# Moving the weight loads behind the query and key loads on the transfer queue of an attention loop

## The chip, the cores and the metric

The kernel runs on one core of a Trainium2 chip. The metric is device time in microseconds (us), the median of the runs shown. The engines are TensorE (PE; its weight loads are shown apart as PEld), VectorE (DVE), ScalarE (ACT), GpSimd (POOL) and SyncE (SP). SP computes nothing here: it works down a list of transfers, each of which may have to wait for a semaphore first, and what stands behind a waiting one waits as well. ACT issues some transfers too, between its own instructions.

## The reference

Two transformer blocks run one after the other on a sequence of 1024 tokens of width 1024, all in float32. The change touches the second block's attention and the matrix products beside it:

```
q, k, v: 16 heads of 64
s = (q k^T) / 8 - slope[h] * distance, masked to a union of three dilated windows
o = softmax-weighted v (the three dilations mixed by their denominators)
y_b = o * silu(b_gate)
y_a = gelu(a_u) * mixed(gelu(a_v)) * silu(a_gate)
merged = sigmoid(g_a) * (y_a @ w_proj_a) + sigmoid(g_b) * (y_b @ w_proj_b)
x = x + merged @ w_out
```

`a_gate`, `b_gate`, `g_a` and `g_b` are columns of `h @ w_in`, that is dense products of the normed input. The kernel computes them during the attention.

## The kernel before

Every dense product is made in units of 128 output columns. A unit reads one block of weights, 128x1024 numbers (512 KB), from memory into one of two buffers of `w_raw`. Each float32 number is then split into two rounded parts: ACT casts the block to `w_hi` (L1428, the step `w`), and POOL subtracts to get `w_lo` (L785). PE multiplies in three passes (L927, L928, L929), 48 matmuls for a unit. A buffer of `w_raw` may be loaded again when the split of the block that was in it is done: `load` waits for the count `w_lo` (L545).

The attention part handles 8 pairs of heads. For each pair J there are four stages, m = 0 to 3, and in each stage PE works through one dense unit, number 4J+m, in 16 groups of 3 matmuls. Between the groups it does steps of the attention: `s` score chunks, `t` transposes of probabilities, `o` products with v, `v` and `c` transposes of v. Stages 0 and 1 are the early and late part of the first head, 2 and 3 those of the second. What stands between which groups is written out in `PE_STEPS`; the order of ACT and DVE in a stage is written out in `ACT_STEPS` and `DVE_STEPS`. Each engine keeps strictly to its list. The lists of the stages with odd m begin, for ACT, with `w v0 v1 a O e4 e5 p0 e6 e7`, and for DVE with `v0 v1 r4 r5 r6 r7 r0 r1 l0 r2 r3`.

The steps that matter later:

- `w` (ACT, L1428) in stage m casts the weights of the following unit, 4J+m+1. So in stage 1 it casts unit 4J+2, and in stage 3 unit 4J+4.
- `v0 v1` (stage 1 only): ACT copies v out of the accumulators (L1958), DVE makes the lower parts (L2688). PE's second score chunk of stage 1, `s5` (L1266), waits for the first of these, because it writes where v stood.
- `O` (ACT, L1888) copies half of an attention result; `e` (ACT, L1861) are exponentials.
- `p0` (ACT, L1884) takes the upper part of turned probabilities, `l0` (DVE, L2635) the lower; PE's next transpose, `t1` (L1294), waits for `l0`.
- `classes` (POOL, L868 and L870) reorders the keys and queries of the head in stages 0 and 2. It comes behind the split of the stage's weights. It is the last reader of the raw query and key, so `load_qk` waits for it (L658 and L661).

SP's loop over the pairs holds, per pair, four weight loads (L546), two loads of query and key of a head (`load_qk`, four transfers of 256 KB, L661 and L662), the load of the next v (`load_v`, L667), the next slice of the other branch (`load_mixed`, L684), and twice `swap_stats`, an exchange of a few softmax numbers between partitions through memory (L671 to L679). `swap_stats(., 0)` waits for the last exponential of stage 1, `swap_stats(., 1)` for that of stage 3. `load_mixed` waits until the slice before has been stored (`sp_ya`), which ACT does in `store` (L1905), after POOL has multiplied it by its gate (`ya_up`, L885).

Of the kernel before, what the change touches and what calls it, by code (L numbers as in the profile page):

```python
# [36 lines left out]
PAIRS = HEADS // 2  # L37
# [15 lines left out]
U_ATT = V_DUO + 2 * V_DUOS  # L53
# [9 lines left out]
def where(c):  # L63

    if c < 2:
        return 1 - c
    if U_GU <= c < U_DOWN:
        tile, up = (c - U_GU) // 2, (c - U_GU) % 2
        return 33 + 2 * tile + up + 8 * (tile // 8)
    if U_DOWN <= c < U_W:  # L70
        n, m = (c - U_DOWN) // 8, (c - U_DOWN) % 8
        return (49, 73, 93)[n] + m
    if U_W <= c < V_DUO:
        return W_QKV + c - U_W
    if V_DUO <= c < U_ATT:
        q, s = (c - V_DUO) // 2, (c - V_DUO) % 2
        if is_av(q):
            return W_AV + av_tile(q) + s
        if is_au(q):
            return W_AU + au_tile(q) + s  # L80
        return W_QKV + qkv_tile(q) + s
    return c
# [94 lines left out]
def steps_before(m):  # L177

    return 12 * (m // 2) + 4 * (m % 2)
# [73 lines left out]
def two_blocks(nc, xT, weights, vecs, gate_up, mix_w, mix_b, dist, logm, ident, out):  # L253
# [5 lines left out]
    with ctx:  # L259
# [281 lines left out]
        def _(sp):  # L541
            def load(u):

                if u.c >= 2:
                    sp.wait_ge(w_lo, u.count(-1))  # L545
                sp.dma_start(WR[:, u.slot].rearrange("p k c -> p (k c)"),  # L546
                             weights[where(u.c) if u.reg is None else u.count()]).then_inc(w_raw[u.slot], 16)
# [106 lines left out]
            def load_qk(j, h, first):  # L654

                if not first:
                    sp.wait_ge(q_lo, 4 * j + 2 * h)
                    sp.wait_ge(k_lo, 4 * j + 2 * h)  # L658
                for t, sm, c in ((Q2, q_in, 0), (K2, k_in, 1)):
                    src = d_qkv[3 * j + c, h * DH:(h + 1) * DH, :]  # L660
                    sp.dma_start(t[0:DH], src).then_inc(sm, 16)  # L661
                    sp.dma_start(t[DH:P], src).then_inc(sm, 16)  # L662

            def load_v(j, first):
                if not first:
                    sp.wait_ge(vt_step, 5 * j)
                sp.dma_start(VT[:], d_qkv[3 * j + 2]).then_inc(v_in, 16)  # L667

            def swap_stats(pair, h):

                sp.wait_ge(ttr, pair.count(24, steps_before(2 * h + 1) + 8))  # L671
                sp.wait_ge(ex, pair.count(24, steps_before(2 * h + 1) + 8))
                for side in range(2):
                    sp.dma_start(d_stat[side], LATE[:, 0, 8 * side:8 * side + 8]).then_inc(stat_moved, 16)
                sp.wait_ge(stat_moved, pair.count(224, 112 * h + 32))
                sp.dma_start(LATE[:, 1, 8:16].rearrange("p (b t) -> p b t", t=2),
                             d_stat[0].rearrange("(b a) (r t) -> (a r) b t", b=4, t=2)).then_inc(stat_moved, 16)
                for b in range(4):
                    sp.dma_start(LATE[32 * b:32 * b + 32, 1, 0:8].rearrange("a (r t) -> a r t", t=2),  # L679
                                 d_stat[1].rearrange("(a r) (b t) -> b a r t", r=4, t=2)[b]).then_inc(stat_moved, 16)  # L680

            def load_mixed(j):
                sp.wait_ge(sp_ya, 16 * j + 16)
                sp.dma_start(MXL[:], d_mix[j + 1]).then_inc(mx_in, 16)  # L684
# [25 lines left out]
            for n in (2, 3):  # L710
                sp.wait_ge(sp_mx[n], 32)
            with sp.Fori(0, PAIRS - 1) as j:
                load(Unit(U_ATT + 2, j, 4))
                load(Unit(U_ATT + 3, j, 4))
                load_qk(j, 1, False)
                swap_stats(Pair(0, j), 0)
                load(Unit(U_ATT + 4, j, 4))
                load_v(j + 1, False)
                load(Unit(U_ATT + 5, j, 4))
                load_mixed(j)  # L720
                load_qk(j + 1, 0, False)
                swap_stats(Pair(0, j), 1)
            load(Unit(U_ATT + 4 * (PAIRS - 1) + 2))
            load(Unit(U_ATT + 4 * (PAIRS - 1) + 3))
            load_qk(PAIRS - 1, 1, False)
            swap_stats(Pair(PAIRS - 1), 0)
            load(Unit(U_ATT + 4 * (PAIRS - 1) + 4))
            load(Unit(U_ATT + 4 * (PAIRS - 1) + 5))
# [175 lines left out]
        def _(pe):  # L904
# [267 lines left out]
            for n, tiles in enumerate(DOWN_TILES):  # L1172
                of = [kept(8 * n + k) for k in range(tiles)]
                his, los = [h for h, _ in of], [x for _, x in of]
                unit(Unit(U_DOWN + 8 * n), H=his, L=los, nk=tiles, ready=(m_ready, 8 * n),
                     banks=None if n else ([(joined, 4 * DUOS)], [(evac, U_DOWN)]))
                for m in range(1, 8):
                    unit(Unit(U_DOWN + 8 * n + m), H=his, L=los, nk=tiles)
# [241 lines left out]
        def _(act):  # L1420
# [479 lines left out]

            def store(pair, m):

                if m == 1:
                    act.wait_ge(ya_up, pair.count(1, 1))
                    act.dma_start(d_ya[pair.index()], MXL[:]).then_inc(sp_ya, 16)  # L1905
                elif m >= 2:
                    act.wait_ge(evac, pair.unit(m).count(1))
                    act.dma_start((d_ga, d_gb)[m - 2][pair.index()], GAB[:, m - 2]).then_inc(sp_t[m - 2], 16)
# [14 lines left out]
            def stage(pair, m, before=None, done=None, head=True):  # L1923
                if m == 1 and not done:
                    act.wait_ge(sp_mx[3], 32)
                for kind, n in steps(ACT_STEPS[m % 2], bool(before), bool(done), head, m):
# [6 lines left out]
                    elif kind == "O":  # L1933
                        o_part(*done)
                    elif kind == "q":
                        head_q(*after(pair, m))
                    elif kind == "k":
                        act.wait_ge(s_ready, pair.count(24, steps_before(m) + 4))
                        head_k(*after(pair, m))
                    elif kind == "K":  # L1940
                        class_keys(pair, m // 2)
                    elif kind == "j":
                        late_normed(*before, n)
                    elif kind == "x":
                        exp_gaps(*before)
                    elif kind == "w":
                        split(pair.unit(m).plus(1))
                    elif kind == "a":
                        gate(*before)
                    elif kind == "d":  # L1950
                        store(*before)
                    elif kind == "y" and m == 1:
                        store_y(done[0])
                    elif kind in "vc":
                        if kind == "v" and n == 0 and done:
                            act.wait_ge(pv, pair.count(16, 0))
                        act.wait_ge(vt_step, pair.count(5, n + (1 if kind == "v" else 4)))
                        act.copy((VHL if kind == "v" else VCL)[:, :, 4 * n:4 * n + 4, 0:DH].rearrange("p h b d -> p b h d"),  # L1958
                                 PA[:, n].rearrange("p (b h d) -> p b h d", h=2, d=DH)).then_inc(v_hi, 1)
# [4 lines left out]
            for kind, k in steps(ACT_REST):  # L1964
                if kind == "O":
                    o_part(final, 2)
                elif kind == "p":
                    p_hi(final, 3, k)
                elif kind == "w":
                    split(Unit(U_PA + 1))  # L1970
                elif kind == "x":
                    exp_gaps(final, 3)
                elif kind == "j":
                    late_normed(final, 3, k)
                elif kind == "a":
                    gate(final, 3)
                    store(final, 3)
                elif kind == "X":
                    gated_hi(k)
# [890 lines left out]
```

## Time and profile before

| | |
|---|---|
| runs, median (lowest to highest) | 2341.3 us (2339.34 to 2341.39) |
| profiled execution | 2341.3 us, span 2339.3 us |
| PE busy | 99% of the span |
| DVE, ACT, POOL busy | 56%, 39%, 39% |
| granted TensorE clock, mean | 0.999 |
| traffic of memory | 102 GB/s over the span |
| loads of weights | 163 of 512 KB each, median 3.6 us to landing |
| attention stages | from about 1499 to 2055 us of the span |

The busy share of PE says that nearly any pause of PE lengthens the kernel. A row of the timeline gives the start in the span, the duration, engine and line, the operation, what is written and read, the count of merged instructions, and in brackets how long the engine had been idle before and who released it. "To landing" is the time from the issue of a transfer until its data are in place.

### The profile page before, as it was taken

What the parts mean: (1) busy time and instruction counts of PE and PEld (TensorE: products, weight loads), DVE (VectorE), ACT (ScalarE), POOL (GpSimd) and SP (SyncE); (2) the same over time, 40 slices, a digit from 0 to 9 for tenths busy, and PEclk for the clock granted to TensorE, in tenths of its full rate; (3) what the DMA queues carried; (4) which work ended last, traced back from release to release, by engine and by line L of the source; (5) the groups of instructions that cost most, each with busy time, mean ns of one, the idle gap of its engine ahead of it and who ended that gap; (6) DMA issues with size and microseconds to landing.
All of it is one profiled execution on the core that took longest, in us unless ns stands there. A gap on an engine that the chain in (4) does not pass through costs nothing.

```text
span 2339.3 us, 30937 instructions
## 1 busy us (share of the span) xinstructions
PE 2306.3 (99%) x11190; PEld 1921.2 (82%) x11190; DVE 1313.9 (56%) x1815; ACT 903.3 (39%) x1452; POOL 910.4 (39%) x589
## 2 busy tenths in 40 slices
PE   9999999999999999999999999999999999999999
PEld 7888888888888878888888888888888888878887
DVE  6445764854444442246845444677887787842435
ACT  5422323233323331233344223556666656631112
POOL 4322222255555533332555555533443343423322
PEclk9999999999999999999999999999999999999999
DMA  4111222242222243222322323433333333253233
GB/s 167 64 46 37 92 89 99 82 153 81 81 81 81 82 163 107 81 99 111 115 77 73 111 101 109 162 102 115 100 107 102 97 116 109 91 189 126 91 116 117
DMA packets 93970, 240.99 MB, mean 103 GB/s; under 512 B 30928, under 2 KB 35504, under 8 KB 93744
## 3 DMA queue, kind: packets, MB, share of 16 engines
q1 hardware_dynamic: 77504, 183.50, 24.0%
q10 hardware_dynamic: 16368, 56.15, 6.1%
q8 instruction: 66, 1.08, 0.2%
q14 instruction: 32, 0.26, 0.0%
HBM read 179.18 MB, written 60.42 MB: 102 GB/s over the span
## 4 chain that ended last, share of the span: by engine, by line
PE 89%; DVE 5%; issue 4%; DMA 1%; ACT 0%; SPq 0%; DVEq 0%; ACTq 0%
PE dense L927 17%; PE dense L928 17%; PE dense L929 17%; PE dense L1119 9%; PE dense L1121 9%; PE dense L1120 9%; DVE att_p_late L2623 1%; PE aux L1266 1%; PE aux L1311 1%; PE aux L1267 1%; DVE att_p_split L2635 1%; PE aux L1318 1%; PE aux L1208 1%; PE aux L1073 1%; PE aux L1294 1%
## 5 line engine op out<-in xcount | busy, mean ns | idle before, releaser
L785 POOL TENSOR_TENSOR w_lo<-w_raw,w_hi 128x512 fp32r<-128x512 f32 x246 | 376.9, 1553 | 966.6 <-ACT w_hi L1428 957.6
L927 PE MATMUL dense<-x_hi,w_hi 128*128 128x512 f32 x1424 | 570.5, 401 | 0.7 <-DVE x_lo L2063 0.7
L929 PE MATMUL dense<-x_hi,w_lo 128*128 128x512 f32 x1424 | 557.1, 391 | 0.0
L928 PE MATMUL dense<-x_lo,w_hi 128*128 128x512 f32 x1424 | 557.0, 391 | 0.0
L1428 ACT CAST w_hi<-w_raw 128x1024 fp32r<-128x1024 f32 x121 | 127.0, 1050 | 543.8 <-PE dense L929 532.0
L841 POOL TENSOR_TENSOR w_lo<-w_sums,w_hi 128x512 fp32r<-128x512 f32 x144 | 230.1, 1607 | 229.0 <-ACT w_hi L1594 228.9
L929 PEld LDWEIGHTS dense<-x_hi,w_lo 128*128 128x128 f32 x1424 | 267.8, 188 | 57.9
L927 PEld LDWEIGHTS dense<-x_hi,w_hi 128*128 128x128 f32 x1424 | 268.7, 189 | 46.7 <-issue 1.2
L928 PEld LDWEIGHTS dense<-x_lo,w_hi 128*128 128x128 f32 x1424 | 268.8, 189 | 43.3
L1119 PE MATMUL dense<-x_hi,w_hi 128*128 128x512 f32 x576 | 226.0, 392 | 1.1 <-DVE work L2395 0.9
L1120 PE MATMUL dense<-x_lo,w_hi 128*128 128x512 f32 x576 | 224.5, 390 | 0.0
L1121 PE MATMUL dense<-x_hi,w_lo 128*128 128x512 f32 x576 | 224.5, 390 | 0.0
L1594 ACT CAST w_hi<-w_sums 128x512 fp32r<-128x512 f32 x144 | 89.1, 620 | 238.5 <-DVE w_sums L2329 169.2
L1119 PE MATMUL dense<-x_sums_split,w_hi 128*128 128x512 f32 x432 | 168.4, 390 | 0.0
L1121 PE MATMUL dense<-x_sums_split,w_lo 128*128 128x512 f32 x432 | 168.4, 390 | 0.0
L1120 PE MATMUL dense<-x_sums_split,w_hi 128*128 128x512 f32 x432 | 168.3, 390 | 0.0
L927 PE MATMUL dense<-work_split,w_hi 128*128 128x512 f32 x352 | 137.4, 390 | 1.6 <-DVE work_split L2345 1.5
L929 PE MATMUL dense<-work_split,w_lo 128*128 128x512 f32 x352 | 137.2, 390 | 0.0
L928 PE MATMUL dense<-work_split,w_hi 128*128 128x512 f32 x352 | 137.1, 390 | 0.0
L2287 DVE TENSOR_TENSOR residual<-dense,residual 128x1024 f32<-128x1024 f32 x32 | 39.2, 1225 | 169.2 <-PE dense L929 169.2
L1119 PEld LDWEIGHTS dense<-x_hi,w_hi 128*128 128x128 f32 x576 | 108.2, 188 | 23.6 <-DVE work L2395 1.3
L1121 PEld LDWEIGHTS dense<-x_hi,w_lo 128*128 128x128 f32 x576 | 108.2, 188 | 22.4
(330 smaller groups left out, 3971.0 us busy)
## 6 DMA issues: line engine op xcount, KB each, us to landing
w_raw<-weights SPq DMA_DIRECT2D x163, 512.0 KB, 3.6
w_raw_b<-weights SPq DMA_DIRECT2D x34, 512.0 KB, 4.4
kept_qkv<-work ACTq DMA_DIRECT2D x24, 512.0 KB, 3.1
kept_m<-work ACTq DMA_DIRECT2D x22, 512.0 KB, 2.6
work<-kept_m SPq DMA_DIRECT2D x22, 512.0 KB, 3.4
residual<-xT SPq DMA_DIRECT2D x16, 512.0 KB, 6.9
kept_x<-residual ACTq DMA_DIRECT2D x16, 512.0 KB, 2.6
att_q<-kept_qkv SPq DMA_DIRECT2D x32, 256.0 KB, 3.9
```

What stands on the lines that cost most here:

```text
L785: last = pool.tensor_tensor(WL[:, u.slot, at4], WR[:, u.slot, at4], WH[:, u.slot, at4].bitcast(f32), ALU.subtract)
L841: pool.tensor_tensor(WL[:, h // 2, at4], quarter(p, i), WH[:, h // 2, at4].bitcast(f32), ALU.subtract).then_inc(*((d_lo, 1) if i < 6 else ...
L927: pe.matmul(dst, WH[:, u.slot, k], hi, start=(k == 0), stop=False)
L928: pe.matmul(dst, WH[:, u.slot, k], lo, start=False, stop=False)
L929: last = pe.matmul(dst, WL[:, u.slot, k], hi, start=False, stop=(k == nk - 1))
L1073: last = pe.matmul(PA[:, 2 + c // 8, c % 8 * CHUNK:(c % 8 + 1) * CHUNK], VS[h][:, c], SC[:, h % 2, c // 2, c % 2 * CHUNK:(c % 2 + 1) * CHUNK],
L1119: pe.matmul(bank(b), wh, hi[:, j], start=(first and j == 0), stop=False, skip_group_check=True)
L1120: pe.matmul(bank(b), wh, lo[:, j], start=False, stop=False, skip_group_check=True)
L1121: last = pe.matmul(bank(b), wl, hi[:, j], start=False, stop=(j == 3), skip_group_check=True)
L1428: act.copy(WH[:, u.slot], WR[:, u.slot]).then_inc(w_hi, 1)
L1594: act.copy(WH[:, h // 2, 4 * (h % 2):4 * (h % 2) + 4], quarter(p, i)).then_inc(*((d_hi, 1) if i < 6 else (w_hi, 2)))
L2287: dve.tensor_tensor(XR[:, k], PD[:, u.slot], XR[:, k], ALU.add).then_inc(evac, 1)
```

## The change

SP's loop is put in another order. In each turn of the loop the query and key of the pair's second head are loaded ahead of the first two blocks of weights instead of behind them. The next two blocks of weights, which stood right behind the first exchange and behind the load of v, now both stand behind the load of the next pair's query and key. The last pair's code, outside of the loop, is changed in the same way at its first load. On ACT the store of the other branch's slice is issued at the end of stage 1 instead of in stage 2.

```diff
             with sp.Fori(0, PAIRS - 1) as j:
+                load_qk(j, 1, False)
                 load(Unit(U_ATT + 2, j, 4))
                 load(Unit(U_ATT + 3, j, 4))
-                load_qk(j, 1, False)
                 swap_stats(Pair(0, j), 0)
-                load(Unit(U_ATT + 4, j, 4))
                 load_v(j + 1, False)
-                load(Unit(U_ATT + 5, j, 4))
                 load_mixed(j)
                 load_qk(j + 1, 0, False)
+                load(Unit(U_ATT + 4, j, 4))
+                load(Unit(U_ATT + 5, j, 4))
                 swap_stats(Pair(0, j), 1)
+            load_qk(PAIRS - 1, 1, False)
             load(Unit(U_ATT + 4 * (PAIRS - 1) + 2))
             load(Unit(U_ATT + 4 * (PAIRS - 1) + 3))
-            load_qk(PAIRS - 1, 1, False)
...
             def store(pair, m):
 
-                if m == 1:
+                if m == 0:
                     act.wait_ge(ya_up, pair.count(1, 1))
                     act.dma_start(d_ya[pair.index()], MXL[:]).then_inc(sp_ya, 16)
```

SP's list at the head of the loop, before the change (`w_raw` is the weight buffer, `att_q` and `att_k` the query and key; ISA rows are waits and counter work):

```order
L546 ISA
L546 DMA w_raw<-weights 128x1024
L546 ISA
L546 DMA w_raw<-weights 128x1024
L657 REGISTER_ALU
L661 ISA
L661 DMA att_q<-kept_qkv 64x1024
L662 DMA att_q<-kept_qkv 64x1024
L661 ISA
L661 DMA att_k<-kept_qkv 64x1024
L662 DMA att_k<-kept_qkv 64x1024
L671 ISA
```

And with the change:

```order
L661 ISA
L661 DMA att_q<-kept_qkv 64x1024
L662 DMA att_q<-kept_qkv 64x1024
L661 ISA
L661 DMA att_k<-kept_qkv 64x1024
L662 DMA att_k<-kept_qkv 64x1024
L545 REGISTER_ALU
L546 ISA
L546 DMA w_raw<-weights 128x1024
L546 ISA
L546 DMA w_raw<-weights 128x1024
L671 ISA
```

The two weight loads, units 4J+2 and 4J+3, have moved behind the four transfers of query and key and behind their waits.

SP further on in the same turn, behind the first exchange (one piece of the difference; `att_v` is v, the rows of L683 and L684 belong to the slice of the other branch):

```order
-L546 ISA
-L546 DMA w_raw<-weights 128x1024
 L666 ISA
 L667 ISA
 L667 DMA att_v<-kept_qkv 128x1024
-L546 ISA
-L546 DMA w_raw<-weights 128x1024
 L683 ISA
 L684 ISA
```

The loads of units 4J+4 and 4J+5 leave this place. They come back behind the query and key of the next pair, ahead of the second exchange (L671 on):

```order
 L661 DMA att_k<-kept_qkv 64x1024
 L662 DMA att_k<-kept_qkv 64x1024
+L546 ISA
+L546 DMA w_raw<-weights 128x1024
+L546 ISA
+L546 DMA w_raw<-weights 128x1024
 L671 REGISTER_ALU
 L674 DMA kept_stats<-late_stats 128x8 x2
```

Nothing but the exchange stands between them and the end of the turn. On ACT, at the end of the first stage 1 (`kept_ya<-att_mixed` is the store, `att_v_classes` the step `c0`):

```order
 L1716 CAST att_k_hi<-att_k 128x1024
 L1958 CAST att_v_classes<-aux 128x4x2x64
+L1905 DMA kept_ya<-att_mixed 128x1024
 L530 UNCONDITIONAL_BRANCH
 L530 ISA
```

The store is now the last instruction of stage 1; it stood behind three compute steps of stage 2. PE, DVE and POOL keep their orders.

## Rows read from the trace of the kernel before

**Rows 1.** Waits of PE in the attention stretch, longest: engine, line, who released it, total, times, longest.

```profile
PE aux L1311 <- DVE att_p_split L2635: 9.4, 8, 1.4
```

**Rows 2.** Waits of SP in the same stretch, the one before query and key.

```profile
SPq L658 <- POOL att_k_lo_classes L868: 30.9, 15, 2.6
```

**Rows 3.** SP in order of time, one pair of heads: start, duration, what.

```profile
1633.10 10.39 SPq L546 DMA_DIRECT2D w_raw<-weights  x2
...
1647.19 0.55 SPq L661 DMA_DIRECT2D att_q<-kept_qkv  x1
...
1649.15 0.55 SPq L662 DMA_DIRECT2D att_k<-kept_qkv  x1
...
1667.20 0.42 SPq L546 DMA_DIRECT2D w_raw<-weights  x1
...
1684.78 0.55 SPq L661 DMA_DIRECT2D att_q<-kept_qkv  x1
...
1686.74 0.55 SPq L662 DMA_DIRECT2D att_k<-kept_qkv  x1
```

**Rows 4.** Time to landing of query, key, and of two weight blocks in a row.

```profile
DMA to landing us min/median/max: 3.5/3.7/4.0
...
DMA to landing us min/median/max: 4.4/4.6/4.9
...
L546 SPq DMA_DIRECT2D w_raw<-weights x2: 342/342/342, 1506.5 to 1507.1; - x2
...
DMA to landing us min/median/max: 3.4/3.7/4.1
```

**Rows 5.** ACT in order of time, stage 1 and stage 3.

```profile
1651.02 1.05 ACT L1428 CAST w_hi<-w_raw 128x1024 fp32r<-128x1024 f32 x1
1652.62 1.07 ACT L1958 CAST att_v_split<-aux 128x512 fp32r<-128x512 f32 x2 [0.55 <-PE aux L1228]
...
1687.26 1.05 ACT L1428 CAST w_hi<-w_raw 128x1024 fp32r<-128x1024 f32 x1
...
1690.91 0.51 ACT L1861 ACTIVATE att_p_late<-att_p_late,late_stats 128x256 f32<-128x256 f32 x1 [0.33 <-DVE late_stats L2581]
...
1691.54 0.59 ACT L1884 CAST att_p_split<-aux 128x512 fp32r<-128x512 f32 x1
```

**Rows 6.** DVE in order of time, stage 1 and stage 3.

```profile
1653.23 1.29 DVE L2688 TENSOR_TENSOR att_v_split<-aux,att_v_split 128x512 fp32r<-128x512 f32 x2 [0.71 <-ACT att_v_split L1958]
...
1694.27 0.69 DVE L2635 TENSOR_TENSOR att_p_split<-aux,att_p_split 128x512 fp32r<-128x512 f32 x1
```

**Rows 7.** PE in order of time, stage 1 and stage 3.

```profile
1654.48 0.28 PE L1266 MATMUL aux<-att_k_hi,att_q_split 128*128 128x256 f32 x1
...
1695.43 0.49 PE L1294 MATMUL aux<-identity,att_p_early 128*128 128x128 f32 x3
```

**Rows 8.** The first pair, in order of time: ACT, SP, PE.

```profile
1512.53 1.05 ACT L1428 CAST w_hi<-w_raw 128x1024 fp32r<-128x1024 f32 x1 [0.92 <-PE dense L929]
...
1513.64 0.55 SPq L662 DMA_DIRECT2D att_k<-kept_qkv  x1
...
1514.92 0.39 PE L1266 MATMUL aux<-att_k_hi,att_q_split 128*128 128x256 f32 x1
```

**Rows 9.** POOL's gate product and ACT's first copy of stage 2.

```profile
1667.54 3.37 POOL L885 TENSOR_TENSOR att_mixed<-att_mixed,att_a_gate 128x1024 f32<-128x1024 f32 x1
...
1670.01 0.58 ACT L1888 COPY att_o_half<-aux 64x512 f32<-64x512 f32 x1
```

**Rows 10.** Just behind the attention: a wait of PE, then stretches (PE, PEld, DVE, ACT, POOL busy; clock; DMA).

```profile
PE aux L1287 <- DVE att_p_late L2623: 2.7, 2, 2.3
...
2060.00:2062.00 2.00, 0.12 (x1) 0.12 (x2) 2.00 (x3) 0.83 (x1) 1.67 (x2) 0.92 1.02 418
2062.00:2064.00 2.00, 2.00 (x7) 1.78 (x8) 1.94 (x5) 0.97 (x2) 0.00 (x0) 0.50 0.65 254
2064.00:2066.00 2.00, 2.00 (x12) 1.69 (x10) 1.52 (x2) 1.53 (x2) 0.00 (x0) 0.73 0.31 125
```

## The prediction

> **What bounds the kernel now.** I read the page's busy shares first: PE is the only engine near its limit, and the attention is where it has gaps. Next came the waits of PE inside the attention stretch. The largest is 9.4 us over 8 pauses, behind DVE, and no wait of PE there is released by a transfer [rows 1]. So the loads are hidden before the change, and the most that another order of them could win is a share of small pauses. The question is what they cost if they come later. I therefore asked the timeline of SP for one pair, then that of ACT, since ACT's cast is the first user of a weight block.
>
> SP waits ahead of the query and key of each head, 15 times, for POOL's `classes` [rows 2]. Of the four weight loads of a pair, those of units 4J+2 and 4J+4 matter. Before the change the first of them goes out at 1633.1, and ACT casts it at 1651.0, 18 us later [rows 3, 5]. The second goes out at 1667.2 and is cast at 1687.3, 20 us later [rows 3, 5]. Query and key go out between: the first head's four transfers from 1684.8 to 1686.7, the second head's from 1647.2 to 1649.2 [rows 3].
>
> **The change part by part.**
>
> *Weights of unit 4J+2, behind query and key (8 times).* The four transfers cannot go out before 1647.19, because SP waits there for POOL, not for its own list. The weights follow at about 1649.7, which is 1649.15 and the 0.55 us of the last issue [rows 3]. That is 1.3 us ahead of the cast at 1651.02. The four transfers share one queue with them. The first lands at 1647.19 + 3.5 = 1650.7, the last at 1649.15 + 4.9 = 1654.05 [rows 3, 4]: three blocks of 256 KB in 3.35 us, or 2.2 us for the 512 KB of a weight block. Two weight blocks issued 0.6 us apart land 0.6 + 4.1 - 3.4 = 1.3 us apart [rows 4]. I take 1.7, between the two, and keep both as ends. The weights are there at 1654.05 + 1.7 = 1655.75, and the cast starts 4.7 us late.
>
> ACT is strictly in order, so `v0 v1 a O e4` all stand behind the cast. How much of 4.7 us reaches PE? From the start of the cast the shortest chain is 1.0 us of cast, 0.6 us until DVE can start on v (1652.62 to 1653.23), 0.65 us for the first of its two halves [rows 5, 6], and then `s5`: 2.3 us with the hand-overs. Before the change `s5` started 1654.48 - 1651.02 = 3.5 us after the cast [rows 5, 7]. So 1.2 us is covered, 0.55 us of it ACT's own wait in front of v [rows 5], and PE stands for 3.5 us. Seven of these are 24.5 us.
>
> *The first of the eight is dearer.* In stage 1 of the first pair the last key transfer goes out at 1513.64, after the cast at 1512.53 had begun [rows 8]. Weights there at 1513.64 + 4.9 + 1.7 = 1520.2, 7.7 us late. `s5` stood 2.4 us behind the cast, so only 0.1 us is covered: 7.6 us.
>
> *Weights of unit 4J+4, behind the next pair's query and key (7 times).* SP reaches them at 1687.3, when the cast wants to start (1687.26) [rows 3, 5]. By the same step they land at 1686.74 + 4.9 + 1.7 = 1693.3, 6.1 us late. Stage 3 has no v, so DVE and PE go on by themselves until they want `l0` and `t1`. The cover is in three pieces. On ACT between cast and `p0` some 0.6 us was waiting, 0.33 of it in the row of the exponential ahead. `p0` ended at 1692.13 and `l0` began at 1694.27, 2.1 us. `l0` ended at 1694.96 and `t1` began at 1695.43, 0.5 us [rows 5 to 7]. Together 3.2 us, so PE stands for 2.9 us; seven times 20.3 us.
>
> *The other two weight loads* (units 4J+3 and 4J+5) are needed a whole stage later, so their new places cost nothing. Without that cover each would cost what its neighbour does. *v and the mixed slice* now stand ahead of weights instead of behind; nobody waited for either: nothing gained. *The exchanges* keep their releaser, an exponential. In stage 3 that comes late with ACT, but DVE uses the numbers only behind the next stage's first scores.
>
> *The store on ACT.* POOL's product ends at 1667.54 + 3.37 = 1670.9, and ACT's next copy, which now stands behind the store, started at 1670.0 [rows 9]. ACT is held for 0.9 us. Behind it are the copies `O` and `c1`, whose results DVE takes up only behind its own work on the keys. I put it at nothing, with 7 us for all eight as the upper bound.
>
> *The clock.* The new pauses are long for this kernel. The nearest rows lie just behind the attention: PE stood 2.3 us for DVE, with shorter pauses close ahead, and then the granted clock read 0.92, 0.50 and 0.73 in three stretches of 2 us [rows 10], which is the lower level, 1.2 GHz, for part of the time. What that took is 2 x (0.08 + 0.50 + 0.27) = 1.7 us of PE. If it follows all 15 pauses it is 25.5 us, if none, nothing. Pauses of 3 us alone and of 2.3 us in a cluster are alike, but the row is one case; I take half, 12.8 us.
>
> The Trainium skill, in "TensorE: Matmul & The Clock Gate", section "HAM oscillation — how this bites in real kernels", describes a loop in which each wait of PE for a transfer brings the clock back to its half level, turn by turn. By that rule all 15 pauses pay, a result 12.8 us above mine.
>
> The sum is 24.5 + 7.6 + 20.3 + 12.8 = 65.2 us. It stands against the profiled execution's 2341.3 us, which is the median too: 2406.5 us.
>
> On the 1.7 us: the Trainium skill's "DMA: Bandwidth & Descriptors", section "Specifications", gives a fabric ceiling of 435 GB/s, by which 512 KB need an estimated 1.2 us. The sum would then be 15 x 0.5 = 7.5 us smaller. The rows above show nothing that fast.
>
> **The rivals.**
>
> *Every pause drops the clock.* For it: the drop in rows 10 came after a pause shorter than any of mine. Against it: the pauses there came in a group. 2341.3 + 52.4 + 25.5 = 2419 us.
>
> *The weights do not queue behind query and key.* If they ran beside them and landed 3.4 us after their issue, as the first of the pair in rows 4 did, the casts would be late by 2.1 us in stage 1 (0.9 on PE, seven times), 5.1 us in the first pair (5.0 on PE) and 3.4 us in stage 3 (0.2 on PE): 6.3 + 5.0 + 1.4 = 12.7 us, 2354 us. Against it: the four transfers land one behind the other.
>
> *The two weight loads share the rate.* They go out back to back, and if they ran abreast, the first would land with the second, 1.7 us later: 15 x 1.7 = 25.5 us more, and then the clock surely falls each time: 2341.3 + 52.4 + 25.5 + 25.5 = 2445 us. Against it: in rows 4 the first of two landed 3.4 us after its issue, unhindered.
>
> *Not slower.* ACT's lateness would have to be covered whole. That decides at a landing by 1652.2 in stage 1, 2.5 us after the issue, and no block in the rows needed under 3.4. If the pauses of rows 1 vanished as well, because transfers stand differently to the exchanges, 2341 - 9 = 2332 us. Against it: that wait is released by DVE arithmetic.
>
> **How the numbers follow.** The forecast has 66%, and by itself a range from 2388 (1.3 us per block, no drop of the clock) to 2427 (2.2 us, all drops). The clock at every pause has 14%, weights beside query and key 9%, the shared rate 6%, not slower 5%. From 2372 to 2434 I leave out the last three, 20%. Below 0.2%, some 5 us, a measurement of this kernel can't tell a change from none. Slower by more: 66 + 14 + 9 + 6 and a little of the last, 96%; within 2%; faster 2%.
>
> **What would show it.** In the timeline of the changed kernel, in stage 1, SP's weights right behind the last key, and ACT idle for 4 to 5 us ahead of L1428, released by a transfer of `w_raw`; in stage 3 some 6 us. Among the waits of PE, L1266 behind DVE's `att_v_split` with 8 pauses near 3.5 us, and L1294 behind L2635 with 7 near 2.9. Outside of the attention nothing moves. The store shows right if ACT's wait for it stays under 1 us and DVE doesn't wait for `O`. The clock term is right if the granted clock is below 1.00 in about half of the stages with odd m. The prediction is wrong if weights land within 4 us of their issue behind query and key, or if ACT's wait doesn't turn up on PE.

## The result and the profile after

The changed kernel takes 2407.8 us in the median (2406.2 to 2408.9, 4 runs) against 2341.15 us (2339.3 to 2341.4, 4 runs) before, where the table of the kernel before has 2341.3: a ratio of 1.0286, with a 95% interval of 1.0268 to 1.0304. It is 66.6 us slower. The profiled execution of the changed kernel took 2415.5 us, with a span of 2413.5 us, more than any of the four runs; the comparisons within a trace below are made against this time, 74.2 us above the profiled execution before.

The busy shares of the kernel before, then of the changed kernel (engine, busy us, share of the span, instructions):

```profile
span 2339.3 us, 30937 instructions
...
PE 2306.3 (99%) x11190; PEld 1921.2 (82%) x11190; DVE 1313.9 (56%) x1815; ACT 903.3 (39%) x1452; POOL 910.4 (39%) x589
```

```profile
span 2413.5 us, 30951 instructions
...
PE 2331.4 (97%) x11190; PEld 1937.5 (80%) x11190; DVE 1316.7 (55%) x1815; ACT 898.0 (37%) x1452; POOL 906.4 (38%) x589
```

PE now stands idle for 82.1 us instead of 33.0 (49.1 more), and is busy for 25.1 us longer with the same 11190 matmuls. The two add up to the 74.2 us. The first part are pauses; the second is for the most part a slower clock, 22.5 us of it by the count below.

The waits of PE in the attention stretch, and those of ACT that concern the change (line, who released it, total, times, longest):

```profile
PE aux L1266 <- DVE att_v_split L2688: 31.3, 8, 7.8
PE aux L1294 <- DVE att_p_split L2635: 19.6, 14, 3.2
PE aux L1311 <- DVE att_p_split L2635: 9.3, 8, 1.3
...
ACT w_hi L1428 <- DMA w_raw<-weights: 83.6, 15, 8.7
ACT att_o_half L1888 <- POOL att_mixed L885: 12.9, 7, 1.9
```

And the second of them in the kernel before:

```profile
PE aux L1294 <- DVE att_p_split L2635: 2.2, 7, 0.3
```

The wait at L1311 is as it was [rows 1]. The first is new, and the second was 2.2 us in 7 pauses before; 31.3 + 17.4 = 48.7 us are nearly all of PE's added idle time. Both are released by DVE, which alone would hide the cause. ACT's row names it: the cast L1428 now waits 15 times for a transfer of weights, which it never did in this stretch.

One stage 1 and one stage 3 of the changed kernel, in order of time, SP first, then ACT, DVE and PE:

```profile
1673.65 0.55 SPq L662 DMA_DIRECT2D att_k<-kept_qkv  x1
1674.45 0.91 SPq L546 DMA_DIRECT2D w_raw<-weights  x2
...
1680.22 1.04 ACT L1428 CAST w_hi<-w_raw 128x1024 fp32r<-128x1024 f32 x1 [4.80 <-DMA w_raw<-weights]
...
1681.79 1.29 DVE L2688 TENSOR_TENSOR att_v_split<-aux,att_v_split 128x512 fp32r<-128x512 f32 x2 [4.77 <-ACT att_v_split L1958]
...
1682.53 0.39 PE L1266 MATMUL aux<-att_k_hi,att_q_split 128*128 128x256 f32 x1 [3.39 <-DVE att_v_split L2688]
```

```profile
1637.05 0.55 SPq L662 DMA_DIRECT2D att_k<-kept_qkv  x1
1637.80 0.95 SPq L546 DMA_DIRECT2D w_raw<-weights  x2
...
1643.32 1.05 ACT L1428 CAST w_hi<-w_raw 128x1024 fp32r<-128x1024 f32 x1 [5.83 <-DMA w_raw<-weights]
...
1648.29 0.55 PE L1294 MATMUL aux<-identity,att_p_early 128*128 128x128 f32 x3 [2.39 <-DVE att_p_split L2635]
```

The two blocks of weights leave 0.8 us behind the last key. The cast starts 5.8 and 5.5 us after their issue. Read downwards, the wait gets shorter from engine to engine, 4.8, 4.8, 3.4 us in stage 1, and 5.8, 2.4 us in stage 3: what is missing is cover. Before, ACT cast right away [rows 5], and PE ran through [rows 7].

The clock around the pause at 1682.5 in the changed kernel (stretch, PE, PEld, DVE, ACT, POOL busy with counts, granted clock, DMA share, GB/s):

```profile
1680.00:1682.00 2.00, 0.00 (x0) 0.00 (x0) 0.21 (x1) 1.78 (x3) 0.65 (x1) 1.00 0.31 121
1682.00:1684.00 2.00, 1.47 (x6) 1.09 (x6) 1.76 (x6) 1.98 (x4) 1.86 (x2) 0.76 0.00 0
1684.00:1686.00 2.00, 2.00 (x9) 1.90 (x8) 0.33 (x1) 1.36 (x5) 0.00 (x0) 0.50 0.00 0
1686.00:1688.00 2.00, 2.00 (x12) 1.63 (x12) 0.89 (x6) 1.03 (x4) 0.00 (x0) 0.89 0.00 0
```

It falls just as work goes on, to the lower level of 1.2 GHz, and 2 x (0.24 + 0.50 + 0.11) = 1.7 us are gone, the same figure as in rows 10. Read in pieces of 1 us from 1480 to 2120 us, the clock was low in 13 places: at all 8 pauses of stage 1 and at 5 of the 7 of stage 3. Two of them cost 3.4 us, the others 1.7. The shortfall adds up to 25.6 us, 22.5 of it while PE worked. Before, the only fall between 1480 and 2120 us was the one behind the attention [rows 10], and in the attention there was none.

### The profile page after: what moved, and what is told of

Same layout as the page of the kernel before. It is cut to its first block, busy times and chain, and to the rows that moved or that the text cites. A ratio compares the mean times of both kernels' runs of the same rounds, so it can differ in the third digit from the quotient of the medians.

```text
span 2413.5 us, 30951 instructions
## 1 busy us (share of the span) xinstructions
PE 2331.4 (97%) x11190; PEld 1937.5 (80%) x11190; DVE 1316.7 (55%) x1815; ACT 898.0 (37%) x1452; POOL 906.4 (38%) x589
## 4 chain that ended last, share of the span: by engine, by line
PE 74%; issue 13%; POOL 6%; DVE 3%; DMA 2%; SPq 1%; ACT 1%; POOLq 0%; ACTq 0%; DVEq 0%
PE dense L927 14%; PE dense L929 13%; PE dense L928 13%; PE dense L1119 9%; PE dense L1121 9%; PE dense L1120 9%; POOL att_k_lo_classes L868 2%; DMA w_raw<-weights 2%; POOL w_lo L785 2%; POOL att_mixed L885 1%; POOL att_v_by_class L882 1%; POOL att_q_classes L870 1%; POOL att_y L890 1%; PE aux L1208 1%; PE aux L1073 1%
## 5 line engine op out<-in xcount | busy, mean ns | idle before, releaser
L1428 ACT CAST w_hi<-w_raw 128x1024 fp32r<-128x1024 f32 x121 | 126.9, 1049 | 625.9 <-PE dense L929 527.7
```

The costliest lines, as they stand in the source:

```text
L1428: act.copy(WH[:, u.slot], WR[:, u.slot]).then_inc(w_hi, 1)
```

## The experiments

All are compared with runs of the kernel before on the same chip and in the same session. "Pauses" are the totals of the waits of PE named above.

**Stage 1 alone, stage 3 alone.** The two halves of SP's reordering, each on the kernel before (in stage1_only the last pair's first load, outside of the loop, is moved as well):

```diff
--- stage1_only
+                load_qk(j, 1, False)
                 load(Unit(U_ATT + 2, j, 4))
                 load(Unit(U_ATT + 3, j, 4))
-                load_qk(j, 1, False)
                 swap_stats(Pair(0, j), 0)
```

```diff
--- stage3_only
-                load(Unit(U_ATT + 4, j, 4))
                 load_v(j + 1, False)
-                load(Unit(U_ATT + 5, j, 4))
...
                 load_qk(j + 1, 0, False)
+                load(Unit(U_ATT + 4, j, 4))
+                load(Unit(U_ATT + 5, j, 4))
```

> Only the blocks of units 4J+2 and 4J+3 go behind the query and key; the rest of SP's list and the store are as before. Late weights theory: PE pauses at L1266 alone, 8 times, as long as in the changed kernel (31.3 us in all), and the clock falls at all of them, about 1.6 us each: 31 + 13 = 44 us slower, 2385 us (2380 to 2390). If instead the moved store or the later blocks 4J+4 carry the loss: under 10 us slower.

> Only the blocks of units 4J+4 and 4J+5 go behind the next pair's query and key. Late weights theory: PE pauses at L1294, 7 times, 17 us in all, with the clock falling at some five of them: 17 + 8 = 25 us slower, 2366 us (2360 to 2372). With stage1_only this should add up to the whole change (66 us). If the two parts hinder each other through common transfers, the two alone would add up to clearly less.

Measured: stage1_only 2385.5 us against 2340.7 us, ratio 1.0195 (1.0179 to 1.0211), 44.9 us slower; stage3_only 2362.4 us, ratio 1.0091 (1.0076 to 1.0107), 21.8 us slower. Together 66.7 us, and the whole change costs 66.6. The waits in the attention stretch, stage1_only:

```profile
PE aux L1266 <- DVE att_v_split L2688: 29.8, 8, 7.0
...
PE aux L1294 <- DVE att_p_split L2635: 2.1, 7, 0.3
...
ACT w_hi L1428 <- DMA w_raw<-weights: 40.5, 8, 7.9
```

And stage3_only:

```profile
PE aux L1294 <- DVE att_p_split L2635: 18.7, 14, 2.9
...
ACT w_hi L1428 <- DMA w_raw<-weights: 40.6, 7, 6.3
```

Each half brings its own wait and leaves the other's place as it was. ACT's lateness less PE's pause is the cover. In stage 1 it is (32.6 - 22.8) / 7 = 1.4 us without the first pair, which had 7.9 and 7.0 us; of its 7.9 us of ACT's idle time 0.9 stood there before the change [rows 8], so that nothing was covered there. In stage 3 it is (40.6 - 16.5) / 7 = 3.4 us, with 2.2 us of small pauses taken off the 18.7. The clock fell in 8 places in the first and in 4 in the second.

**The store alone.** Only `store` on ACT is changed (`if m == 0`), SP is as before.

> Only the store of the other branch's slice is moved, to the end of stage 1. My theory: ACT waits 1 to 2 us for POOL's product in each pair and nobody waits for ACT, 0 us (within 2 us of before). Rival: ACT held ahead of its copies delays DVE and PE, 0.5 to 1 us in each of 8 pairs, 4 to 8 us slower.

Measured: 2339.6 us against 2340.7 us, ratio 0.9997 (0.9988 to 1.0006). ACT's wait in front of the copy and PE's waits at L1294, store_only:

```profile
ACT att_o_half L1888 <- POOL att_mixed L885: 12.9, 7, 1.9
...
PE aux L1294 <- DVE att_p_split L2635: 2.2, 7, 0.3
```

ACT does stand still for 1.9 us in each of 7 pairs, twice what the prediction had, and it reaches nobody. One of the seven, store_only:

```profile
1670.01 0.34 ACTq L1905 DMA_DIRECT2D kept_ya<-att_mixed  x1
1670.81 0.58 ACT L1888 COPY att_o_half<-aux 64x512 f32<-64x512 f32 x1 [1.89 <-POOL att_mixed L885]
```

ACT was free at 1668.9 and POOL's product ended at 1669.85; these are the predicted 0.9 us. The rest is the issue of the store itself: the copy begins 0.8 us after it.

**The blocks needed later.** On the kernel before, only the loads of units 4J+3 and 4J+5 go behind the query and key that follow.

> Only the blocks needed a stage later (4J+3 and 4J+5) go behind query and key; the blocks of 4J+2 and 4J+4 stay where they were. My theory: a whole stage of slack hides them, 0 us (within 2 us). Rival: any 512 KB next to query and key disturbs the other transfers or the exchange, over 5 us slower.

Measured: 2339.9 us, ratio 0.9996 (0.9987 to 1.0005). Half of the moved loads cost nothing. It is not loads behind query and key that cost, but loads whose user is near.

**Added work in the pauses.** This takes the clock and the pauses apart: PE transposes the same data again and again into the same place just ahead of where it would stand. On the changed kernel, and for comparison on the kernel before:

```diff
+FILL, FILL_T = 7, 5
...
-                for b in range(4):
+                for b in list(range(4)) * (1 + FILL * q):
                     i = 4 * q + b
                     last = pe.transpose(PA[:, q, b * P:(b + 1) * P], VT[:, i * P:(i + 1) * P], IDN[:])
...
-                    for b in range(k, 4):
+                    for b in list(range(k, 4)) * (1 + FILL_T if m == 2 and k == 0 else 1):
```

> The changed kernel with work added on PE just ahead of its pauses: the four transposes of v's second half are done 8 times over instead of once (28 more, about 2.9 us, 8 times), and the first transposes of stage 3 six times over (20 more, about 2.1 us, 8 times), into the same place with the same data. Clock theory: the pauses are the wait for weights, so they end when they ended; the added work lies inside of them, PE's longest pauses fall from 3.4 and 2.4 us to under 1, the clock no longer falls (but for the first pair, where 5 us of pause are left), and the kernel gets faster by some 18 us in spite of 5% more work, 2390 us (2385 to 2396). Rival: the clock costs nothing of its own: not faster than the changed kernel, 2408 to 2412 us.

> The same added transposes in the kernel before, as the price list of the filler: no pause to hide in, so 8 x 2.9 + 8 x 2.1 = 40 us less at most 2 us of small pauses: 2379 us (2374 to 2383).

Measured: fill_before 2384.1 us against 2341.4 us, so the added work costs 42.7 us where nothing hides it (the low clock behind the attention is a part of that: its shortfall was 5.1 us in the profiled execution of fill_before and 1.7 before). In the changed kernel it costs less than nothing: fill_after 2396.3 us, ratio 1.0237 (1.0220 to 1.0254) where the changed kernel has 1.0286 (1.0268 to 1.0304). It is 11 us faster with 43 us more work. PE's busy time in fill_before and in fill_after, what is left of the first of PE's pauses in fill_after, and the attention stretch of fill_after and of the changed kernel (same columns as above):

```profile
PE 2349.2 (99%) x11574; PEld 1962.8 (82%) x11574; DVE 1314.5 (55%) x1815; ACT 904.5 (38%) x1452; POOL 910.5 (38%) x589
```

```profile
PE 2352.4 (98%) x11574; PEld 1962.3 (82%) x11574; DVE 1316.2 (55%) x1815; ACT 897.7 (38%) x1452; POOL 907.1 (38%) x589
...
PE aux L1269 <- DVE att_v_split L2691: 4.6, 3, 4.3
...
1495.00:2110.00 615.00, 588.14 (x3374) 497.47 (x3374) 438.57 (x953) 344.12 (x734) 214.85 (x120) 1.00 0.32 97
```

```profile
1495.00:2100.00 605.00, 537.81 (x2831) 447.62 (x2830) 418.09 (x905) 326.29 (x693) 205.54 (x115) 0.96 0.31 93
```

The mean clock is back from 0.96 to 1.00; in pieces of 1 us it is low in 2 places instead of 13. The gain is less than the 18 us expected. The added work costs 42.7 us and not 40; the rest of the difference is not accounted for. The clock's part shows in PE's busy time: the added work made it 42.9 us longer in the kernel before, but only 21.0 us in the changed one (2352.4 against 2331.4). The other 21.9 us are what the slower clock had taken. So the clock's cost is shown by its removal, and not only by the rows: some 20 us of the 74 in the profiled executions.

**One block between queries and keys.** On the kernel before, the block of 4J+2 is issued behind the two query transfers and ahead of the two key transfers, and 4J+3 behind these. It asks whether the place in the queue sets the landing. The function that loads query and key (the calls of it in the loop and behind it are changed to match):

```diff
                 for t, sm, c in ((Q2, q_in, 0), (K2, k_in, 1)):
                     ...
+                    if between is not None and c == 0:
+                        load(between)
```

> The kernel before, with the block of unit 4J+2 between the two query and the two key transfers of the second head, and that of 4J+3 behind the keys; all else as before. Queue theory: only the two query transfers are ahead of the block, so it lands about 1.9 us after the last of them, the cast is some 2.5 us late, 1.2 us of that is covered, PE pauses 1.3 us in seven pairs and 5 us in the first, and the clock falls in the first alone: 9 + 5 + 2 = 16 us slower, 2357 us (2351 to 2362). If the lateness did not come from the queue but from the waiting for POOL alone, the block would land as late as in stage1_only less 1.2 us of issues, 8 x 1.2 us off 45: 35 us slower.

> The kernel of one_between once more, on the same chip as keys_held, for the comparison: 2364 to 2371 us, ACT's waits for w_raw 29 us, PE's at L1266 18 us, a landing 5.9 us after the issue in pair 2.

Measured: 2367.6 us, ratio 1.0120 (1.0103 to 1.0138), and again 2367.4 us, ratio 1.0117 (1.0100 to 1.0134). It is 26 us slower, not 16: outside of the range and between the two values that I had set against each other. PE's pauses at L1266 were 18.1 and 20.5 us, ACT's waits 28.8 and 31.1 us. The landing of the block in one pair, one_between:

```profile
L546 SPq DMA_DIRECT2D w_raw<-weights x1: 376/376/376, 1657.2 to 1657.2; - x1
DMA to landing us min/median/max: 5.9/5.9/5.9
```

It took 5.9 us here with two transfers ahead of it, and 5.7 with four in stage 1 of the changed kernel shown above. Over all eight pairs it took 4.6 to 6.1 us, 5.4 in the mean, and in one_between_2 5.0 to 6.5, 5.7 in the mean. My count of 5 was missing something.

**The rate shared with the second block.** In the changed kernel, the second of each two blocks goes behind the exchange that follows, in the seven turns of the loop.

> The changed kernel with the second block of each two (4J+3, 4J+5) issued behind the exchange that follows, so that the first has the queue's end to itself. Queue in order: the first block lands as before, 2407 us (2404 to 2410). Rival, the two blocks share the rate: the first lands 1.5 us sooner, 15 x 1.5 = 22 us and some falls of the clock less, 2375 to 2385 us.

Measured: 2409.1 us, ratio 1.0289 (1.0272 to 1.0306), as the changed kernel. ACT's waits, apart:

```profile
ACT w_hi L1428 <- DMA w_raw<-weights: 81.5, 15, 8.2
```

That is 83.6 us less 2.1, over 14 blocks whose follower was moved. A weight block behind a weight block takes next to nothing from it.

**Keys held back.** one_between, but the keys and the second block wait until ACT has cast the first block (`sp.wait_ge(w_hi, ...)` behind `load(between)`).

> As one_between, but the two key transfers and the second block are issued only when ACT has cast the first block, so that nothing stands behind that block in the queue. If the transfers issued behind a block that itself is queued slow it down (one_between: 5.9 us from issue to landing, where I had counted on 5): it now lands 4.8 to 5 us after its issue, ACT waits 1 us less in each pair, 29 - 8 = 21 us in all, PE pauses 10 us in all, and the time is 2353 to 2358 us against 2368 of one_between. If the block is slow only by what is ahead of it: ACT's waits stay at 29 us, PE's at 18, 2366 to 2370 us.

Measured: 2357.4 us, ratio 1.0069 (1.0052 to 1.0086), 10 us less than one_between_2 on the same chip. ACT's waits and PE's pauses, keys_held:

```profile
PE aux L1267 <- DVE att_v_split L2689: 11.9, 8, 4.8
...
ACT w_hi L1429 <- DMA w_raw<-weights: 22.6, 8, 5.7
```

Against 31.1 us in one_between_2, ACT waits 8.5 us less, 1.1 us for each of 8 blocks (0.8 against the 28.8 us of one_between). The block now lands 4.2 to 5.0 us after its issue, 4.6 in the mean. So what is issued behind a block that is itself still queued holds it up, by about 1 us in the mean and very unevenly. Two things were held back together here, the key transfers and the second block; since a weight block right behind did next to nothing in the changed kernel (apart), I put it down to the keys. What makes the difference between the two kinds, 64 rows or 128, was not tried.

**The block ahead.** The changed kernel again, but when SP has waited for POOL, the block goes out first and query and key behind it (an excerpt of the same function; its own wait for the buffer is left out, as the expectation says):

```diff
                 sp.wait_ge(q_lo, 4 * j + 2 * h)
                 sp.wait_ge(k_lo, 4 * j + 2 * h)
+                sp.dma_start(WR[:, ahead.slot]..., weights[...]).then_inc(w_raw[ahead.slot], 16)
                 for t, sm, c in ((Q2, q_in, 0), (K2, k_in, 1)):
```

> The changed kernel, but within the wait for POOL's classes the first block (4J+2, 4J+4) goes out ahead of the query and key transfers instead of behind them; so it still waits for POOL, and only its place in the queue is mended. Its own wait for the split of the block before is left out, since POOL has done that split before the classes. Strict queue: the block lands 3.3 us after its issue, ahead of the cast in stage 1 and 0.9 us behind it in stage 3, where 3.4 us is covered; only the first pair pays, some 2 us: 2343 us (2341 to 2346). Sharing: in one_between the block landed 5.9 us after its issue with only the queries ahead of it and the keys behind. If what is issued behind a block slows it, it lands here 4.5 to 5.5 us after its issue, up to 1.5 us late in stage 1 (covered) and 2 to 3 us in stage 3 (covered): the time is the same but for the first pair (4 us), and ACT's waits for w_raw give it away, 1.5 us or more in each stage 1 and 2 us or more in each stage 3 against 0 and 0.9.

Measured: 2343.5 us against 2340.5 us, ratio 1.0015 (1.0006 to 1.0024). Of 66.6 us, 3.0 are left. The waits, and one stage 1 and one stage 3, block_ahead:

```profile
PE aux L1267 <- DVE att_v_split L2689: 2.2, 1, 2.2
...
ACT w_hi L1429 <- DMA w_raw<-weights: 10.9, 8, 3.1
...
1691.76 1.05 ACT L1429 CAST w_hi<-w_raw 128x1024 fp32r<-128x1024 f32 x1 [1.30 <-DMA w_raw<-weights]
...
L660 SPq DMA_DIRECT2D w_raw<-weights x1: 357/357/357, 1650.3 to 1650.3; - x1
DMA to landing us min/median/max: 3.1/3.1/3.1
```

The one pause of PE is that of the first pair, 2.2 us. In stage 3 the cast is still about 1 us late, seven times, and not one of these reaches PE: the cover of 3.4 us holds. So SP's wait for POOL costs at most these 3 us by itself; the rest of the loss was made by the 1 MB put ahead of the block.

No kernel here is faster than the one before by more than its measurement can tell: store_only and second_blocks have its time.

## Why the prediction was right, and where it was not

*The bound and the victims.* That no transfer was waited for, and that the blocks of 4J+2 and 4J+4 alone were near their user, held: second_blocks and store_only cost nothing, stage1_only and stage3_only all.

*Landing.* I had weights 6.6 us behind the issue of the last key, and the cast 4.7 us late in stage 1, 7.7 in the first pair and 6.1 in stage 3. In the trace the cast starts 6.6 us behind that issue (1673.65 to 1680.22) and 6.3 to 7.4 elsewhere. ACT's idle time ahead of it is 4.4 to 5.6 us in stage 1 and 5.5 to 6.7 in stage 3. In the first pair it is 8.7 us, but 0.9 of that was there before [rows 8], which leaves 7.8 us of lateness. In the changed kernel the step is right, but its reason, a queue worked off strictly in order, is not whole: what is issued behind a queued block can slow it as well, which one_between and keys_held showed. In the changed kernel only a weight block stands behind the block, so the reason was not put to the test there.

*Cover in stage 1* was put at 1.2 us and came out at 1.4, and at 0.1 us in the first pair, where it was nothing; the pauses at 24.5 + 7.6 = 32.1 us, measured 23.5 + 7.8 = 31.3.

*Cover in stage 3* was mis-sized a little: 3.2 us predicted, 3.4 measured, so pauses of 2.5 us where I had 2.9, and 17.4 us in all instead of 20.3.

*The clock* is the term that failed in size. I took half of 15 x 1.7 us, 12.8 us, because rows 10 were a single case. It fell in 13 places, and PE was busy 25.1 us longer in the profiled execution, 22.5 us of it by the clock rows of the attention. My rival "every pause drops the clock" was nearer on this term, and so my sign of "about half" of the stages was missed. The Trainium skill's "TensorE: Matmul & The Clock Gate", section "HAM oscillation — how this bites in real kernels", describes a loop in which each wait of PE for a transfer, some 3 to 5 us, brings the clock down. I carried this over to all 15 pauses, also to the seven that I had put at 2.9 us. The trace agrees in 13 of the 15; two of 2.4 us did not bring it down.

*The sum.* 2406.5 us predicted, 2407.8 in the median. The closeness is partly luck. In the profiled execution the pauses are 48.7 us instead of 52.4 and PE's longer busy time 25.1 instead of 12.8, and 2415.5 lies 9 us above the forecast. The timed runs were lower: their mean clock was 0.989 to 0.991 against 0.988, 2.4 us for each thousandth. Their pauses have no trace, so how their 66.6 us divide is known only to that extent.

*The store.* Priced at nothing, and nothing it was. But ACT is held for 1.9 us and not 0.9, because the store's own issue was left out, and the sign of "under 1 us" was missed.

*The other rivals.* "The weights do not queue behind query and key" fell with the trace: 5.8 us from issue to use. "The two loads share the rate" fell with apart. "Not slower" would have needed landings within 2.5 us, and the shortest here, with nothing ahead of it, took 3.1.

## What to carry to other kernels

In a hand-ordered transfer queue, list for each load two times, from when it may go and when its first user starts, and put the one with the smaller gap first. A load with a gap of a stage can stand behind anything; one with a few microseconds cannot stand behind a megabyte, and in an in-order engine its lateness holds up everything behind its user. Look for the first engine whose wait names a transfer, not for the one on the critical chain, since PE's rows here named only DVE. Where a pause can bring TensorE's clock down, count that as well: here 1.7 us in most cases, after 13 of 15 pauses of 2.1 us and more.

## What the runs showed of the hardware

- In stage 3 (L1294) pauses of PE of 2.1 to 3.2 us brought the granted clock to its lower level in 5 of 7 cases; in stage 1 (L1266) pauses of 3.0 to 7.8 us did in all 8. The length alone does not settle it: in one_between_2 the clock read 0.53 and then 0.50 from 1956 on, after a pause of 1.8 us that ended at 1954.8, and stayed at 1.00 after one of 2.7 us that ended at 1595.1. Work without use, put where PE would have stood, made the kernel 11 us faster.
- With nothing ahead of it a 512 KB block landed 3.1 to 3.6 us after its issue in block_ahead although 1 MB was issued right behind it (5.2 us in one of 15 places, at 1546.4, which is not explained: nothing was being moved in the 6 us ahead of it). With the same megabyte ahead of it, in the changed kernel, it took 5.4 to 6.5 us. With two transfers ahead, what was issued behind it added 0.8 to 1.1 us in the mean. The Trainium skill's "DMA: Bandwidth & Descriptors", section "Queues, rings and completion order", says that each DMA engine takes descriptors in ring order while a later one may finish its write first; the first fits the 3.1 to 3.6 against 5.4 to 6.5 us, and the added 0.8 to 1.1 us show that the order is not the whole story, though not why.
